# Which engine copies the transposed attention probabilities out of PSUM, in the mixer of the first token group

**Profiler page.** One profiled execution on the slowest core, in us unless ns is written; L12 is line 12 of the kernel. 1 busy time (PEld: TensorE's weight loads), 2 busy tenths in 40 slices (PEclk: granted clock), 3 DMA queues, 4 the chain that ended last, 5 costly groups with the idle time before them and its releaser, 6 DMA issues.

```text
span 2781.9 us, 46892 instructions
## 1 busy us (share of the span) xinstructions
PE 2690.0 (97%) x18660; PEld 2567.2 (92%) x18660; DVE 1753.6 (63%) x2819; ACT 1424.8 (51%) x2339; POOL 521.2 (19%) x483
## 2 busy tenths in 40 slices
PE   8999998999999999999999999989999999999998
PEld 8999898888989998999999999988888899889998
DVE  5444649865789453585654446688667885436765
ACT  5433536566555664464443335456665555545543
POOL 1000207321214320120010001253222143102000
PEclk9999999999999999999999999999999999999999
DMA  5343333353543443344543334333444434433654
GB/s 170 117 160 123 135 124 119 122 168 136 182 129 113 142 151 104 126 152 168 179 138 133 126 121 137 120 123 127 172 147 162 120 127 140 146 101 115 205 182 137
DMA packets 107737, 389.33 MB, mean 140 GB/s; under 512 B 19776, under 2 KB 42240, under 8 KB 76800
## 3 DMA queue, kind: packets, MB, share of 16 engines
q1 hardware_dynamic: 106480, 383.65, 41.2%
q10 hardware_dynamic: 1040, 2.69, 0.3%
HBM read 376.10 MB, written 10.19 MB: 139 GB/s over the span
## 4 chain that ended last, share of the span: by engine, by line
PE 82%; DVE 10%; ACT 4%; issue 2%; POOL 2%; DMA 1%; SPq 0%; DVEq 0%; POOLq 0%; ACTq 0%
PE ps L1745 24%; PE ps L1747 23%; PE ps L1746 23%; DVE wr L321 3%; POOL proj_a L1297 2%; ACT wr L314 1%; PE ps L1071 1%; PE ps L1083 1%; DVE shared L1453 1%; PE ps L928 1%; DVE shared L1445 1%; DVE proj_a L1503 1%; PE ps L824 1%; ACT L1202 1%; ACT L1781 1%
## 5 line engine op out<-in xcount | busy, mean ns | idle before, releaser
L314 ACT ACTIVATE wr<-stage 128x1024 fp32r<-128x1024 f32 (+1 forms) x668 | 693.1, 1038 | 1157.9 <-PE ps L1747 1133.9
L321 DVE TENSOR_TENSOR wr<-stage,wr 128x1024 fp32r<-128x1024 f32 (+1 forms) x668 | 829.9, 1243 | 174.0 <-ACT wr L314 166.8
L1745 PE MATMUL ps<-hr_a,wr 128*128 128x384 f32 x1904 | 647.9, 340 | 18.4 <-DMA cst<-in_consts 13.8
L1747 PE MATMUL ps<-hr_a,wr 128*128 128x384 f32 x1904 | 638.2, 335 | 0.0
L1746 PE MATMUL ps<-hr_a,wr 128*128 128x384 f32 x1904 | 638.0, 335 | 0.0
L1745 PE MATMUL ps<-hr_b,wr 128*128 128x256 f32 x1904 | 552.6, 290 | 13.6 <-DVE wr L321 11.9
L1746 PE MATMUL ps<-hr_b,wr 128*128 128x256 f32 x1904 | 541.4, 284 | 0.0
L1747 PE MATMUL ps<-hr_b,wr 128*128 128x256 f32 x1904 | 541.3, 284 | 0.0
L1745 PEld LDWEIGHTS ps<-hr_a,wr 128*128 128x128 f32 x1904 | 358.4, 188 | 34.8 <-DMA cst<-in_consts 13.8
L1745 PEld LDWEIGHTS ps<-hr_b,wr 128*128 128x128 f32 x1904 | 367.8, 193 | 23.7 <-DVE wr L321 15.7
L1746 PEld LDWEIGHTS ps<-hr_b,wr 128*128 128x128 f32 x1904 | 368.0, 193 | 0.8
(11 more groups left out here) (331 smaller groups left out, 3802.9 us busy)
## 6 DMA issues: line engine op xcount, KB each, us to landing
stage<-in_wgu SPq DMA_DIRECT2D x176, 1024.0 KB, 4.9
stage<-in_wd SPq DMA_DIRECT2D x128, 512.0 KB, 4.3
stage<-in_w_in SPq DMA_DIRECT2D x48, 1024.0 KB, 5.0
stage<-in_wd SPq DMA_DIRECT2D x64, 384.0 KB, 3.5
stage<-in_w_out SPq DMA_DIRECT2D x16, 1024.0 KB, 4.9
proj_a<-in_ic SPq DMA_DIRECT2D x16, 256.0 KB, 6.1
free_b<-bias_table SPq DMA_DIRECT2D x16, 256.0 KB, 4.3
free_b<-in_kc SPq DMA_DIRECT2D x16, 256.0 KB, 4.9
```

The lines of the kernel that those rows point to most:

```text
L314: act.activation(split_of(b, 0), raw_of(b), ACT.Copy).then_inc(w_hi, 1)
L321: dve.tensor_tensor(split_of(b, 1), raw_of(b), split_of(b, 0).bitcast(F32), ALU.subtract).then_inc(w_lo, 1)
L1745: pe.matmul(out, hi[:, k], v[:, 0, k], start=(n == 0), stop=False)
L1747: mm = pe.matmul(out, lo[:, k], v[:, 0, k], start=False, stop=(n == b.nk - 1))
```

**Old kernel.**

| | before |
|---|---|
| median of three runs | 2783.61 us |
| the profiled execution's own time | 2783.73 us |
| its span in the trace | 2781.9 us |
| TensorE matmul busy | 2690.0 us (97%) |
| VectorE busy | 1753.6 us (63%) |
| ScalarE busy | 1424.8 us (51%) |
| GpSimd busy | 521.2 us (19%) |
| chain that ended last | PE 82%, DVE 10%, ACT 4%, issue 2%, POOL 2% |
| granted TensorE clock, mean | 0.992 of full speed |

**Task.**

```python
def dsa_block(q, qi, wi, k, v, ki, q_pos, topk, rel_bias):
    ...
    s = jnp.einsum('bqhgd,bqjhd->bqhgj', q, k_sel).astype(jnp.float32) * (HEAD_DIM ** -0.5) + bias
    s = jnp.where(valid[:, :, None, None, :], s, -jnp.inf)
    p = jax.nn.softmax(s, axis=-1).astype(v.dtype)
    o = jnp.einsum('bqhgj,bqjhd->bqhgd', p, v_sel)
```

**Change tried.** In the A mixer (`not s`) the copy of a unit's transposed probabilities from PSUM bank 7 to SBUF leaves ScalarE's tick and is put into VectorE's, at the same tick 2 of the unit, with the same waits. On VectorE it stands behind the eviction of the tick's dense block (and the low half of a hidden tile, where there is one) and ahead of the minimum of another unit and of the low half of the weights. The B mixer keeps its copies on ScalarE.

```diff
@@ Mixer.act
                 for of, behind in (("p", 2), ("s", 3)):
                     u = self.unit_at(T, behind, of)
-                    if u is not None:
+                    if u is not None and s:
                         keys = min(self.keys(u), PAST)
                         act.wait_ge(*self.turned.at(u + 1))
@@ Mixer.dve
+                u = self.unit_at(T, 2)
+                if u is not None and not s:
+                    dve.wait_ge(*self.turned.at(u + 1))
+                    if u >= 2:
+                        dve.wait_ge(*self.pv_done.at(u - 1))
+                    elif u == 0:
+                        dve.wait_ge(*self.kv_out.at(48))
+                    dve.tensor_copy(self.pt[:, u % 2, 0:self.keys(u)], ps[:, 7, 0:self.keys(u)]).then_inc(
+                        self.pt_ready.sem, 1)
                 u = self.unit_at(T, 4, "p")
```

**Forecast.** The prediction took TensorE to bound the kernel, stopping now and then for ScalarE. Seven gaps per layer, about 2.2 us, gave some 4.4 us over both layers, taken as 4.0 us: 2779.6 us, range 2777.3 to 2783.3.

**After the run.** About level: a run takes 0.15% less time than it did.

| | before | after |
|---|---|---|
| median | 2783.59 us (20 runs, 2778.19 to 2786.76) | 2778.89 us (20 runs, 2776.22 to 2781.02) |
| span of the profiled execution | 2781.9 us | 2778.1 us |
| VectorE busy | 1753.6 us | 1764.7 us |
| ScalarE busy | 1424.8 us | 1412.2 us |
| granted TensorE clock, mean | 0.992 | 0.992 |

The ratio after to before is 0.9985, with a 95% interval of 0.9979 to 0.9992: faster, by 2.2 to 5.8 us.

The account below looks back on a forecast made before the run.

Parts of the forecast that it names:

- Only seven copies per layer count: A mixer, behind gate blocks: of 48 copies moved only 14, seven per layer, hold up TensorE's transposes; elsewhere nothing waits.
- The mean wait for the copy: Transposes behind gate blocks: the 0.94 us mean wait is not gained, since exp ends only just ahead of the copy.
- The size of a gap's gain: TensorE gaps behind gate blocks: each loses the copy's own place on ScalarE, 0.26 us for 256 keys, 0.37 for 384.
- the seven as half of 256 and half of 384 keys: Seven gaps per layer, half of each size, make about 2.2 us; both layers some 4.4 us.
- A little of the gain coming back as another kind of wait: TensorE's transposes: a wait of another kind takes the old one's place, so 4.0 us is taken instead of 4.4.
- VectorE fits the copies into its idle time: VectorE, busy 20.61 of 40 us: 48 copies of about 0.3 to 0.5 us and a wait fit into idle time.
- strongest way to the other side: VectorE's wait delays low halves and eviction; TensorE loses 0.5 us in 24 ticks, near 2791 us; slower by over 0.2%: 0.07.

**Why the prediction was right, and which terms were mis-sized.**

**Main cause.** In the attention of the first token group TensorE's transposes of the probabilities waited for ScalarE's copy only in the ticks behind a gate block, where ScalarE does the high half of the weights, a table load, SiLU, a second table load, exp and then the copy. Taking the copy off the end of that chain shortened 14 gaps on TensorE. The idle time of the transposes' weight load fell from 21.6 to 16.5 us, 5.1 us; the medians fell from 2783.59 to 2778.89 us, 4.7 us. Two runs show that these 14 are all there is to it: with only the 14 copies beside gate blocks on VectorE the kernel took 2778.56 us, and with only the other 34 there it took 2784.03 us, against 2783.71 us before. The first layer's attention, from the first transposes to the last product with the values, took 98.71 us before, 96.18 us with all 48 moved, 96.22 us with the 14 and 98.76 us with the 34.

**Only seven copies per layer count, one for each gate block that falls into the 24 units: right.** A unit is one tile of queries for one head, and one is started per tick. The trace of before gave 14 waits for the copy, and the two partial kernels just named bear it out.

**The mean wait for the copy, 0.94 us (13.1 us in 14 waits), is not won whole, as the exp ends just ahead of the copy: right.** After the change the same gaps are there, 0.80 to 1.26 us long in the first layer, and end with the exp.

**The size of a gap's gain, put at the copy's own place on ScalarE, from its start to the next instruction's (0.26 us for 256 keys, 0.37 for 384): too small by about 0.06 us.** Measured were 0.32 or 0.33 us and 0.43 or 0.44 us. The missing piece is in how the wait ends. Before, the copy ended at 653.92 us (653.45 + 0.47) and the weight load began at 654.03, 0.11 us later. After, the read of the exp's accumulator ended at 652.41 (652.22 + 0.19) and the load began at 652.46, 0.05 us later. With the copy kept on ScalarE but put ahead of the exp, so that the exp again ends the wait, the gaps of the first layer were 9.2 instead of 9.6 us: 0.4 us over seven gaps, the same 0.06 us each. The other 2.2 us per layer are the copy's own time in the chain. The prediction also counted the seven as half of 256 and half of 384 keys. They were one of 128 (place 0.15 us, 578.52 to 578.67 before; 0.23 us won), three of 256 and three of 384. Their places add up to 2.0 us per layer and not to the forecast 2.2, so this error hid a part of the other: that the sum came as near to the measured 2.5 us per layer as it did is partly luck.

**A little of the gain coming back as another kind of wait, 0.4 us: did not happen.** Over both layers 4.4 us less 0.4 were forecast, the traces show 5.1 us. That 1.1 us is the miss of the sum: 0.4 us for what did not come back and 0.7 us net for the two errors of size above. The median stood 0.7 us under the predicted 2779.6 us, inside the range.

**VectorE fits the copies into its idle time: right.** Its wait of 7.9 us for ScalarE's high halves in the first layer's attention became 0.4 us, and 8.2 us of waiting for the transposes came instead. With each of the 48 copies made twice on VectorE the kernel took 2778.8 us, as with one, and the first layer's attention 96.19 us against 96.18. The prediction's strongest way to the other side, a kernel of 2791 us in which low halves and evictions come late enough to hold up TensorE, does not show even with twice the added work.

**ScalarE's pitch.** In a row of ScalarE instructions the next starts before the last is over: the 384-key copy is busy for 0.47 us and has a place of 0.37 us. The Trainium skill, "ScalarE: Activation LUTs", section "What ACT_TABLE_LOAD costs", puts the overlap of back-to-back activations at about 93 ns, and this trace agrees with 0.10 us. The same section of the Trainium skill puts a change of table at 1283 ns and a drain of about 1380 ns. Here, in the kernel after, the load takes 1.28 us; it starts 0.02 us after the end of the high half (639.28 to 639.30), and the SiLU starts 1.29 us after the load's start (639.30 to 640.59). So the drain shows on neither side of the load, and the measurement decides. With two loads behind each gate block, that is 2.6 us of a chain of 4.8 us (638.22, the start of the high half, to 643.03, the end of the exp's accumulator read).

**What to carry to other kernels.**

In this kernel moving work off an engine paid only where that engine's chain ended last, and there it paid little more than the work's place in the chain (0.44 us for a place of 0.37) and not the wait that carries its name (0.94 us): look at what ended just ahead of it. Count the instances that wait, not the instances moved (here 14 of 48), and read idle time of the weight load and of the matmul as one gap. The engine that takes the work over was safe here because its new wait of 8.2 us fell where it had waited 7.9 us before.

**What had not been expected.**

Who ends a wait has a price of its own. TensorE's weight load began 0.11 or 0.12 us after the end of ScalarE's copy in all seven gaps of the first layer before, and 0.05 us after the end of the read of the exp's accumulator in all seven after. Reordering the two on the same engine, with the same work, took 0.4 us off seven gaps. The cause stays open: the kernel makes TensorE wait for the exp first and for the copy second, so the kind of the ending instruction and its place among the waits change together, and no run separates them.

The copy is a little dearer on VectorE where it is large and cheaper where it is small: 0.226 to 0.559 us there from 128 to 384 keys, against 0.253 to 0.477 us on ScalarE. On the path that difference does not matter, since no copy on VectorE is waited for.
